# First weight chunk in two transfers, decay columns inside its products, first gate product ahead of the last keys

**Profiler page.** The page is one execution under the profiler, slowest core; times in us unless marked ns, Lnnn a source line. Parts: engine busy times, 40 slices in busy tenths (PEclk is TensorE's granted clock), DMA queues, the critical chain, the costliest instruction groups (busy, mean ns, idle before and its releaser), DMA issues.

```text
span 1518.6 us, 22634 instructions
## 1 busy us (share of the span) xinstructions
PE 1476.2 (97%) x8983; PEld 1236.9 (81%) x8983; DVE 1122.0 (74%) x1058; ACT 895.4 (59%) x851; POOL 94.7 (6%) x64
## 2 busy tenths in 40 slices
PE   6999999999989989999999999999999999999998
PEld 6988958999977578788888888888888888888886
DVE  4765355455433478888898888988888988889796
ACT  4540134344324346777776777777777777677674
POOL 2330010000000000000000000000000000000000
PEclk9999999999999989999999999999999999999999
DMA  7541027555553169999999999999999999999993
GB/s 256 185 150 57 12 86 233 170 190 182 193 206 112 56 223 373 384 371 379 394 380 374 395 377 371 391 376 363 386 373 373 392 387 359 375 383 376 381 391 123
DMA packets 194334, 437.97 MB, mean 288 GB/s; under 512 B 5280, under 2 KB 28096, under 8 KB 194160
## 3 DMA queue, kind: packets, MB, share of 16 engines
q1 hardware_dynamic: 189248, 423.64, 75.9%
q0 software_dynamic: 2736, 9.24, 2.4%
q10 hardware_dynamic: 2304, 4.43, 0.8%
HBM read 429.41 MB, written 7.88 MB: 288 GB/s over the span
## 4 chain that ended last, share of the span: by engine, by line
PE 82%; DVE 6%; DMA 5%; ACT 4%; issue 2%; POOL 1%; DVEq 0%; SPq 0%; ACTq 0%; POOLq 0%
PE bank L1502 22%; PE bank L1504 22%; PE bank L1503 22%; DMA weights<-in_moe_w_down 2%; DVE weights_lo L1166 2%; PE bank L1538 2%; PE bank L1861 2%; PE bank L1920 2%; PE bank L1729 2%; DVE ws L984 1%; PE bank L2035 1%; DMA weights<-in_moe_w_up 1%; ACT qkv_hi L635 1%; ACT weights_hi L755 1%; DMA weights<-in_a_w_in 1%
## 5 line engine op out<-in xcount | busy, mean ns | idle before, releaser
L1166 DVE TENSOR_TENSOR weights_lo<-weights,weights_hi 128x2048 fp32r<-128x2048 f32 (+1 forms) x396 | 823.2, 2121 | 143.9 <-ACT weights_hi L755 143.3
L755 ACT ACTIVATE weights_hi<-weights 128x2048 fp32r<-128x2048 f32 (+1 forms) x396 | 685.4, 1781 | 266.4 <-DMA weights<-in_moe_w_up 99.9
L1502 PE MATMUL bank<-weights_hi,expert_x_hi 128*128 128x512 f32 x896 | 355.0, 396 | 1.4 <-DVE expert_x_lo L1380 1.1
L1504 PE MATMUL bank<-weights_hi,expert_x_lo 128*128 128x512 f32 x896 | 349.4, 390 | 0.0
L1503 PE MATMUL bank<-weights_lo,expert_x_hi 128*128 128x512 f32 x896 | 349.3, 390 | 0.0
L1502 PE MATMUL bank<-weights_hi,hidden_hi 128*128 128x512 f32 x520 | 204.4, 393 | 2.2 <-DVE hidden_lo L1204 2.2
L1504 PE MATMUL bank<-weights_hi,hidden_lo 128*128 128x512 f32 x520 | 202.6, 390 | 0.0
L1503 PE MATMUL bank<-weights_lo,hidden_hi 128*128 128x512 f32 x520 | 202.5, 390 | 0.0
L1504 PEld LDWEIGHTS bank<-weights_hi,expert_x_lo 128*128 128x128 f32 x896 | 168.2, 188 | 36.4
L1502 PEld LDWEIGHTS bank<-weights_hi,expert_x_hi 128*128 128x128 f32 x896 | 168.3, 188 | 35.8 <-DVE expert_x_lo L1380 1.2
L1503 PEld LDWEIGHTS bank<-weights_lo,expert_x_hi 128*128 128x128 f32 x896 | 168.5, 188 | 33.4
(11 more groups left out here) (311 smaller groups left out, 1514.3 us busy)
## 6 DMA issues: line engine op xcount, KB each, us to landing
weights<-in_moe_w_down SPq DMA_DIRECT2D x56, 2048.0 KB, 10.0
weights<-in_moe_w_up SPq DMA_DIRECT2D x56, 2048.0 KB, 10.0
weights<-in_moe_w_gate SPq DMA_DIRECT2D x55, 2048.0 KB, 9.8
weights<-in_a_w_in SPq DMA_DIRECT2D x8, 2048.0 KB, 9.1
weights<-in_ffn_w_up SPq DMA_DIRECT2D x11, 1024.0 KB, 5.4
weights<-in_ffn_w_gate SPq DMA_DIRECT2D x11, 1024.0 KB, 5.4
weights<-in_ffn_w_down SPq DMA_DIRECT2D x11, 1024.0 KB, 4.9
weights<-in_a_w_out SPq DMA_DIRECT2D x2, 2048.0 KB, 7.7
```

Of the source, the lines that this page charges most:

```text
L755: act.activation(hi[:, j * n:(j + 1) * n], slot[k][:, j * n:(j + 1) * n], ACT.Copy).then_inc(w_hi[k], 1)
L1166: dve.tensor_tensor(to[:, c], slot[k][:, c], hi[:, c].bitcast(F32), ALU.subtract).then_inc(w_lo[k], 1)
L1502: pe.matmul(dst, ah, bh, start=start, stop=False, skip_group_check=True)
L1504: return pe.matmul(dst, al, bh, start=False, stop=stop, skip_group_check=True)
```

**Old kernel.**

| what | value |
|---|---|
| time, median of 3 | 1517.67 us |
| the profiled execution: time, span | 1520.69 us, 1518.6 us |
| granted TensorE clock, mean | 0.992 |
| busy share of the span: PE, DVE, ACT, POOL | 97%, 74%, 59%, 6% |
| the chain that ended last, PE's share of it | 82% |
| stretch 94.50 to 109.35 us: PE, DVE, POOL busy | 12.51, 10.43, 10.15 us |
| stretch 109.35 to 124.40 us: PE, DVE, POOL busy | 15.05, 12.99, 0.00 us |
| stretch 210 to 1518 us: PE busy, DMA share | 1285.27 us, 0.86 |

**Task.**

```python
def gated_deltanet(hn, w_in, conv_w, a_log, dt_bias, onorm_w, w_out):   # hn: rms_norm(x)
    proj = hn @ w_in                                       # 1024 x (4*1024 + 16)
    qkv = jax.nn.silu(causal_depthwise_conv(proj[..., :3 * A_WIDTH], conv_w))
    gate = proj[..., 3 * A_WIDTH:4 * A_WIDTH]
    b_logit = proj[..., 4 * A_WIDTH:4 * A_WIDTH + A_HEADS]
    a_logit = proj[..., 4 * A_WIDTH + A_HEADS:]
    ...
    q = l2_norm(qkv[..., :A_WIDTH].reshape(shp)) * (A_HEAD_DIM ** -0.5)
    k = l2_norm(qkv[..., A_WIDTH:2 * A_WIDTH].reshape(shp))
    v = qkv[..., 2 * A_WIDTH:].reshape(shp)
    beta = jax.nn.sigmoid(b_logit)
    g = -jnp.exp(a_log) * jax.nn.softplus(a_logit + dt_bias)
    o = gated_delta_rule_chunked(q, k, v, beta, g)
    o = rms_norm(o, onorm_w) * jax.nn.silu(gate.reshape(shp))
    return o.reshape(bsz, L, A_WIDTH) @ w_out
```

**Change tried.** The input comes in one transfer in place of two. Chunk 0 comes in two transfers of 1 MB, the first with a semaphore of its own; the rest of its first half is taken by GpSimd and no longer by VectorE. Half of the decay columns' products are put ahead of the wait for the whole turned input, the other half between the two halves of chunk 0's products; ScalarE's exponential of them comes after chunk 1's rounding. The first gate product goes from behind the last two groups of keys to a place ahead of them; three multiplications of the decay table on VectorE go ahead of the scaling of these keys; the `bmm` products go behind the products of keys. The sums of squares of the first array wait for their own squares alone.

```diff
@@ -313,7 +313,7 @@
 
 
         s_const, s_small, s_relb = sem("s_const"), sem("s_small"), sem("s_relb")
-        s_x = [sem("s_x0"), sem("s_x1")]
+        s_x, s_w0 = sem("s_x"), sem("s_w0")
         s_row = [sem("s_row0"), sem("s_row1")]
         loaded = [sem(f"loaded{k}") for k in range(3)]
         s_ss, s_rstd, s_xn, s_tp = sem("s_ss"), sem("s_rstd"), sem("s_xn"), sem("s_tp")
@@ -399,8 +399,7 @@
 
         @block.sync
         def _(sp):
-            for t in range(NT):
-                sp.dma_start(h[:, t, :], ins["x"][0, t * P:(t + 1) * P, :]).then_inc(s_x[t], 16)
+            sp.dma_start(h[:, :, :], ins["x"][0].rearrange("(t p) d -> p t d", p=P)).then_inc(s_x, 16)
             def load(k, dst, src, free=None, count=0):
 
                 if free is not None:
@@ -410,7 +409,10 @@
             sp.wait_ge(s_const, 16)
             for c in range(10):
                 w, c0 = (w_in[0], 512 * COLS[c]) if c < 8 else (ins["a_w_out"][0], 512 * (c - 8))
-                if c < 3:
+                if c == 0:
+                    sp.dma_start(g8[0][:, 0:4, :], cols(w[0:D // 2], c0, 512)).then_inc(s_w0, 16)
+                    load(0, g8[0][:, 4:8, :], cols(w[D // 2:D], c0, 512))
+                elif c < 3:
                     load(c, g8[c], cols(w, c0, 512))
                 elif c < 9:
                     load(c % 3, g8[c % 3], cols(w, c0, 512), s_proj, 4 * (c - 3) + 4)
@@ -532,9 +534,9 @@
 
             pool.wait_ge(s_const, 16)
             norm_rstd(0)
-            for c in range(1, 6):
-                pool.wait_ge(q_hi, 2 * c + 2)
-                w_ = slice(2048, 4096)
+            for c in range(6):
+                pool.wait_ge(q_hi, 2 * c + 2 if c else 1)
+                w_ = slice(2048, 4096) if c else slice(0, 2048)
                 pool.tensor_tensor(qlo[c % 3][:, w_], slot[c % 3][:, w_], qhi[(c + 1) % 2][:, w_].bitcast(F32),
                                    ALU.subtract).then_inc(q_lop, 1)
 
@@ -627,7 +629,7 @@
                                    bank[6][:, :].rearrange("p (a b) -> p a b", b=P), ACT.Copy).then_inc(s_xta, 1)
 
             def q_round(c, j):
-                if j == 0:
+                if j == 0 or c == 0:
                     act.wait_ge(loaded[c % 3], 16 * (c // 3 + 1))
                     if c >= 2:
                         act.wait_ge(s_proj, 4 * (c - 2) + 4)
@@ -642,9 +644,10 @@
             act.dma_start(wtail, w_in[0][:, 4 * D:4 * D + 16].rearrange("(k p) n -> p k n", p=P)).then_inc(s_tlin, 16)
             for t in range(NT):
                 for q in range(2):
-                    square(0, t, q, s_x[t], 16)
+                    square(0, t, q, s_x, 16)
             turned(0, (0, 1))
-            q_round(0, 0)
+            act.wait_ge(s_w0, 16)
+            act.activation(qhi[1][:, 0:2048], slot[0][:, 0:2048], ACT.Copy).then_inc(q_hi, 1)
             turned(0, (2, 3))
             for t in range(NT):
                 act.wait_ge(s_xta, t + 1)
@@ -676,13 +679,13 @@
             q_round(0, 1)
             act.dma_start(cst[:, n0:], consts[:, n0:]).then_inc(s_cst2, 16)
             row_load(1)
-            act.wait_ge(s_tail, 1)
-            tail = view(bank[5], 0, NC, 8)
-            act.activation(beta, tail[:, :, 0:JP], ACT.Exp, scale=-1.0).then_inc(s_bexp, 1)
             act.wait_ge(s_small, 16 * 4)
             act.activation(alog, alog, ACT.Exp).then_inc(s_soft, 1)
             for j in range(2):
                 q_round(1, j)
+            act.wait_ge(s_tail, 1)
+            tail = view(bank[5], 0, NC, 8)
+            act.activation(beta, tail[:, :, 0:JP], ACT.Exp, scale=-1.0).then_inc(s_bexp, 1)
             act.wait_ge(s_nx, 1)
             link(act.activation(nx, nx, ACT.Exp))
             act.activation(nx, nx, ACT.Ln, bias=K("one")).then_inc(s_soft, 1)
@@ -964,7 +967,6 @@
                 dve.tensor_tensor(qlo[c % 3][:, w_], slot[c % 3][:, w_], qhi[(c + 1) % 2][:, w_].bitcast(F32),
                                   ALU.subtract).then_inc(q_lo, 1)
 
-            q_rest(0, 0)
             for t in range(NT):
                 dve.wait_ge(s_x0h, t + 1)
                 v = lambda x: view(x, 0, KT, T)[:, :, t * P:(t + 1) * P]
@@ -972,9 +974,10 @@
                                   ALU.subtract).then_inc(s_x0l, 1)
 
             q_rest(0, 1)
+            q_rest(1, 0)
 
             def convolve(n):
-                if n % 4 == 0 and n < 20:
+                if n % 4 == 0 and 0 < n < 20:
                     q_rest(n // 4 + 1, 0)
                 ct = 4 * COLS[n // 4] + n % 4
                 dve.wait_ge(s_tap, n + 1)
@@ -1033,16 +1036,16 @@
                 if g == 2:
                     for ct in range(22, 24):
                         convolve(ct)
+                    dve.wait_ge(s_dec, 2)
+                    link(dve.tensor_tensor(dec, dec, wide(rkq[:, 0, :], C), ALU.mult))
+                    link(dve.tensor_tensor(decs, dec, many(K("strict"), NU), ALU.mult))
+                    link(dve.tensor_tensor(dec, dec, many(K("tri"), NU), ALU.mult))
                 dve.wait_ge(s_kvt, g + 1)
                 src = bank[[5, 7][g % 2]][:, :].rearrange("p (a b) -> p a b", b=DH)
                 us = slice(4 * g, 4 * g + 4)
                 link(dve.tensor_tensor(kb[:, us, :], src, wide(kbs[:, us], DH), ALU.mult))
                 dve.tensor_tensor(kd[:, us, :], src, wide(kds[:, us], DH), ALU.mult).then_inc(s_kvs, 1)
 
-            dve.wait_ge(s_dec, 2)
-            link(dve.tensor_tensor(dec, dec, wide(rkq[:, 0, :], C), ALU.mult))
-            link(dve.tensor_tensor(decs, dec, many(K("strict"), NU), ALU.mult))
-            link(dve.tensor_tensor(dec, dec, many(K("tri"), NU), ALU.mult))
             for g in range(4):
                 dve.wait_ge(s_bmm, g + 1)
                 m_ = (decs if g < 2 else dec)[:, 8 * (g % 2):8 * (g % 2) + 8, :]
@@ -1484,18 +1487,21 @@
 
             pe.wait_ge(s_const, 16)
             turn(0)
-            ready(0)
-            pe.wait_ge(s_cwin, 16)
-            pe.transpose(bank[7][:, 0:96], convrow[0:96, :], ident[0:96, 0:96]).then_inc(s_cwt, 1)
-
             tail = view(bank[5], 0, NC, 8)
-            pe.wait_ge(s_tlin, 16)
-            for n in range(NC):
+
+            def tail_columns(n):
                 for kt in range(KT):
                     for hp in range(2):
                         m = pe.matmul(tail[hp * C:hp * C + C, n, :], xt[:, kt, n * C:n * C + C],
                                       wtail[:, kt, hp:16:2], start=kt == 0, stop=kt == KT - 1)
-            m.then_inc(s_tail, 1)
+                return m
+
+            pe.wait_ge(s_tlin, 16)
+            tail_columns(0)
+            tail_columns(1)
+            ready(0)
+            pe.wait_ge(s_cwin, 16)
+            pe.transpose(bank[7][:, 0:96], convrow[0:96, :], ident[0:96, 0:96]).then_inc(s_cwt, 1)
 
             def product(dst, ah, al, bh, bl, start, stop):
 
@@ -1517,15 +1523,18 @@
                 if c == 0:
                     pe.wait_ge(s_x0l, 2)
                     for half in range(2):
-                        pe.wait_ge(q_lo, half + 1)
+                        pe.wait_ge((q_lop, q_lo)[half], 1)
                         for j in range(4):
                             qkv_tile(0, j, half)
+                        if half == 0:
+                            tail_columns(2)
+                            tail_columns(3).then_inc(s_tail, 1)
                     return
                 for j in range(4):
                     pe.wait_ge(s_conv, 4 * (c - 1) + j + 1)
                     for half in range(2):
                         if j == 0:
-                            pe.wait_ge(*((q_lo, c + 2), (q_lop, c))[half])
+                            pe.wait_ge((q_lo, q_lop)[half], c + 1)
                         qkv_tile(c, j, half)
 
             def gate(c, t):
@@ -1564,8 +1573,8 @@
                 pe.matmul(bank[5 + g][:, :], K("later"), lgtri[:, 8 * g:8 * g + 8, :].rearrange("p a b -> p (a b)"),
                           start=True, stop=True).then_inc(s_decmm, 1)
             qkv(4)
-            pe.wait_ge(s_sq, 2)
             for a_ in range(2):
+                pe.wait_ge(s_sq, a_ + 1)
                 for un in range(NU):
                     n, j = divmod(un, JP)
                     for hp in range(2):
@@ -1578,20 +1587,11 @@
             for g in range(4):
                 if g == 2:
                     qkv(5)
+                    pe.wait_ge(s_ssq, 2)
+                    gate(6, 0)
                 if g >= 2:
                     pe.wait_ge(s_kvs, g - 1)
                 token_major(kq[:, 0], g)
-
-            pe.wait_ge(s_ssq, 2)
-            gate(6, 0)
-            for g in range(4):
-                if g % 2 == 0:
-                    pe.wait_ge(s_dbeta, g // 2 + 1)
-                if g:
-                    pe.wait_ge(*((s_kvs, 3), (s_kvs, 4), (s_gate, 1))[g - 1])
-                pe.matmul(bank[[6, 5, 7, 4][g]][:, :], K("chunk_ones"),
-                          (dbeta if g < 2 else drq)[:, 8 * (g % 2):8 * (g % 2) + 8, :].rearrange("p a b -> p (a b)"),
```

(9 more changed lines are left out.)

**Predicted.** The prediction took the first 150 us, where engines hand tiles to each other, as what counts, with TensorE and the weight stream steady behind. Sum: 1517.67 - 4.3 (back) - 0.2 (front) = 1513.2 us, range 1511.0 to 1516.3.

**Effect.** Run time stayed within half a per cent, down by 0.15%.

The kernel after takes 1516.85 us (median of 20 runs, 1514.91 to 1518.81), the kernel before 1518.62 us in 20 runs beside it (1516.48 to 1523.21). The ratio is 0.9985, with a 95% interval of 0.9979 to 0.9991: 2.3 us faster, 1.4 to 3.2 (0.0015, 0.0021 and 0.0009 of 1518.62).

A forecast was written before the change was run, and what follows sets the result against it.

The forecast's parts named there:

- the 4.3 us for the back part: Reordered keys, sums and first gate product: second gate product at about 120 in place of 124.4 us, 4.3 us won.
- the 0.2 us won by the front: Input, chunk 0 and decay columns: 1 us lost to 2 us won at the first tap, 0.2 won likeliest.
- VectorE's last keys, ending at about 118.2: Three decay multiplications, 3.7 us in all, move the last keys' end from 114.53 to about 118.2 us; two sums follow.
- TensorE's gap: Just before 109.35 us TensorE idles about 2.3 us for scaled keys; the first gate product goes there and ahead of it.
- GpSimd's subtraction shut VectorE out: At the front, GpSimd's subtraction (4.57 us) seems to block VectorE, so the rests of the input wait for it.
- the 22.2 it gave: Products of chunk 0 were to start at about 22.2 us, in place of 24.7.
- some 2.8 us of exponentials, logarithm and table load: Two exponentials, a logarithm and its table load, some 2.8 us, between decay columns and first tap, which stays near 34.28.
- within 0.2%: Whole kernel: time within 0.2% of the kernel before; chance 0.21.
- faster: Whole kernel: faster than the kernel before, likeliest 1513.2 us; chance 0.75.

The follow-up runs named there:

- the trace with 122.38: The kernel before with two passes over experts in place of eight; 802.47 us, ratio 0.5295 to the full kernel before.

**Why the prediction was wrong.**

**The main cause.** The time fell by 2.3 us (1.4 to 3.2) because the reordered keys, sums and first gate product bring the second gate product to 86.2 us after the first tap (ScalarE's first step of the convolution), in place of 88.9 to 90.3 in five traces of the old order. With this back part alone, the front as it was, the kernel was 3.5 us faster (2.1 to 4.9). The front part (input in one transfer, first weight chunk in two, decay columns inside its products) takes some of it away by the traces: its first tap comes at 34.5 us where six traces with the old front have 33.4 to 34.3. By the times this is not shown: alone it measured 1.2 us slower, from 0.5 faster to 2.7 slower. That time won here reaches the end was shown by leaving out four of six levels of the solve: the experts started 25.1 us earlier and the kernel was 24.6 us faster (22.5 to 26.6).

Two terms of the sum failed: the 4.3 us for the back part, which the traces put at 2.6 to 4.0, and the 0.2 us won by the front, which by the traces lost 0.25 to 1.1 at the first tap.

**The back part: the mechanism held, its worth was read from one trace.** The prediction put the second gate product at about 120 us, with VectorE's last keys, ending at about 118.2, as what decides; they ended at 118.66 and it started at 120.76. Its rows give a gain of 4.5 us (124.42 less 119.9), of which it wrote 4.3. But the place it was to come from, 124.4, is not where every execution has it: in four traces of the same instructions it started at 124.42, 124.07, 122.69 and 122.38. The 4.3 us were thus 2.6 to 4.0 us, by the distances from the first tap (88.85 and 90.15, less 86.2); the 3.5 us that the back part measured alone has an interval too wide to tell these apart. Some 1.1 us of the difference is the granted clock on the first gate product. In the profiled kernel before, the clock was at 0.86 in the mean from 106 to 118 us, and the first gate product took 7.99 us; in the trace with 122.38 it was 1.00 there and the product took 6.91, the half-clock time having fallen wholly on the products before, which did not delay it (it started 74.9 us after the first tap, against 75.1). That slack is small: with the front part alone the half clock lasted on these products until about 99 us, and the first gate product, though it took 6.91 us too, started 76.35 us after the first tap, so that the second one came at 124.87, 90.3 after it. In the new order VectorE's work leads up to the second gate product, and the distance was 86.2 to 86.3 us in all four traces, with a granted clock from 0.92 to 1.00 between 84 and 125 us. Why the low stretch falls now here, now there, no run shows. The Trainium skill (page "TensorE: Matmul & The Clock Gate", section "What's actually happening") says that the period over which the chip judges TensorE's activity runs freely and does not begin with the kernel, which would fit.

**That the gate product does it: too simple.** The prediction told the gain as the gate product put into TensorE's gap. Moved alone, it brought the second gate product to 121.79 us (88.4 after the first tap) and the time to 0.9998 of before (0.9988 to 1.0007), since the last keys, turned behind it, then left VectorE idle for 1.97 us. The other moves together, with the decay multiplications in that wait and the products of keys ahead of the sums, brought the other 2.1 us; what each of them is worth was not measured.

**The front part: the first tap came near its forecast, in part by luck, and the columns' chain was mis-sized.** The prediction had GpSimd's subtraction shut VectorE out and so delay the rests of the input; these took 3.27 us (4.83 in two other traces of the new front), in place of 2.35. (The 4.57 us that the prediction gives for the subtraction of chunk 4 stand in chunk 5's row; chunk 4's took 4.58.) Products of the first chunk started at 21.27, even earlier than the 22.2 it gave, partly as the whole input was there at 6.00 us, 0.9 later than its first half before and not 3. It also counted some 2.8 us of exponentials, logarithm and table load between the decay columns and the first tap; this took 3.65 (30.89 to 34.54). What it missed is that GpSimd's next subtraction (27.76 to 32.63) lies on VectorE's work on the decay columns: a step of 0.17 us took 1.14 and ended at 32.66, and the exponential, the table load (1.28) and the logarithm led from there to the first tap at 34.5. The earlier start and the longer chain nearly cancel, and so the first tap stayed near 34.28 as forecast. The Trainium skill (page "SBUF — State Buffer", section "SBUF: two separate sides") states that a VectorE operation with two SBUF inputs and a GpSimd operation that reads SBUF exclude each other for a whole instruction. This trace agrees: VectorE's step ended 0.03 us after GpSimd's.

With the decay columns and the work on them put back ahead of the products, and all else as in the change, that step took 0.18, the first tap came at 31.20, and the kernel measured 4.7 us below the kernel before (2.9 to 6.4) in place of 2.3. The products' start, 3.4 us earlier, was real and was lost to this chain. The collision is only a part of the 3.3 us lost at the first tap: some 1.0 us in the trace of the change (1.14 less 0.17), some 1.4 in the change cut to two expert passes (1.54), and nothing with the front part alone, where the columns' sums were read at 31.86 and the step took 0.18. The first tap came at 34.5 in all three. The rest is the columns' later place, inside the products; the two were not run apart.

**The front's 0.2 us won** were reckoned against a first tap of 34.28, the latest of the six traces of the old front. Against 33.4 to 34.3 the new one loses 0.25 to 1.1 us.

**The sum.** By the traces the change is worth 1.6 to 3.7 us at the second gate product (122.38 to 124.42 before, 120.7 after), 2.7 by the mean of the four (123.4), with which the measured 2.3 (1.4 to 3.2) agrees; the forecast was 4.5. The medians of the two parts run alone, 3.5 won and 1.2 lost, come to 2.3 as well, though each interval is wide. The kernel before also measured 1518.62 us beside the kernel after, 0.95 above the 1517.67 that the sum began with. So the time came out 0.55 above the range's upper end, and the change at 0.15% in place of 0.3%: within 0.2%, which got one chance in five, and not the "faster" that got three in four.

**What stays open.** How many executions of the kernel before have the low clock on the gate product was not counted: two traces of four do. Nor was it settled whether the new order meets a low clock more often further on, as one of the four traces with the new back part did near 444 us, where it lost 1.6 us; the other three were at full clock there. Input in one transfer and the first chunk in two were never run apart from each other.

**What to carry to other kernels.**

When a step is moved later to let another start, follow its own consumers too: here the columns' sums were off the path before and led it afterwards, through their later place, a VectorE step shut out by GpSimd in part of the traces, and a table load. A row that falls at half clock shows what one execution paid; read the same row in another execution before it is counted as a gain. A single reordering can be worth little until the engine that feeds the next step is reordered with it.

**What the runs showed of the hardware that was not expected.**

- The same instructions reach the same step up to 2.0 us apart (second gate product at 124.42, 124.07, 122.69, 122.38) by where the granted clock is low: 0.86 from 106 to 118 us in the first, 1.00 in the last. The first tap moves too: products of chunk 0 fall from 0.41 to 0.28 us at 29.5 us in the kernel before (first tap 34.28), and at 27.6 us in the one with the gate product moved alone (33.40). There only the durations show it: the column of the granted clock reads 1.00 from 17 to 34 us in both.
- One transfer of the 1 MB input was used at 6.00 us (6.00 to 6.15 in four traces); as two transfers its halves were used at 5.09 and 8.05 (4.56 to 5.09 and 7.70 to 8.23 in six).
- A VectorE step on 128x16 took 1.14 us beside a GpSimd subtraction (1.54 in another trace, ending with it as well) and 0.17 to 0.18 without one.
- The expert stage of the same instructions differs by up to 4.1 us between single traces (965.0 to 969.1), more than this change moves.
